# Weights cast by the loading DMA and chained by landings, block 0's values in the next chunk, attention's first loads issued in the projection stage

### What is the reference?

```python
def _layer(x, norm_w, w_in, q_gain, k_gain, sinks, w_branch, w_out, rel_bias):
    xn = _rmsnorm(x, norm_w)                                # x: (2, 8320, 1024) with pad and meta rows
    proj = jnp.einsum('bld,dp->blp', xn, w_in)              # w_in: (1024, 5376)
    qa, ka, va, za, qbq, kbk, vbv, zb, gates = jnp.split(proj, SPLIT_POINTS, axis=-1)
    oa = stick_breaking(qa, ka, va)                         # 8 heads x 64, causal over all keys
    ob = sliding_window_gqa(qbq, kbk, vbv, ...)             # 8 q heads, 2 kv heads, window 128
    branches = jnp.stack([oa * silu(za), ob * silu(zb)], axis=2)
    y = jnp.einsum('blgc,gcd->blgd', branches, w_branch)
    g = sigmoid(gates.reshape(b, lp, 2, 1024))
    return x + jnp.einsum('bld,de->ble', jnp.sum(g * y, axis=2), w_out)
```

### What was edited?

Every weight of `w_in` is now loaded by a DMA of GpSimd's queue that reads float32 and writes bf16 straight into its place; the staging buffers, VectorE's casts and their semaphore `w_rdy` are gone. The K, V and QB weights come as rows (two slabs of 128 rows, 512 columns: runs of 2 KB) instead of 128-column slabs (runs of 512 B). The first loads are chained by semaphores on what has landed. The feature weights have 8 buffers instead of 3 and are first loaded in chunks 6 to 13. Block 0's value group moves into chunk 1, with an own place in `vo`; chunk 1's squares begin on half of its activations, and `sumsq(2)` comes after its second value group. Some tiles of `phase_sb` are allocated over the place of `xs`, so that its constants, its first three key chunks and its first queries are loaded while the features are still computed.

```diff
+        with nc.sbuf_tensor("xs", [128, 2, 8 * 512], F32) as xs:
+            T.xs = xs
+        keep = lambda name, shape, dtype: gst.enter_context(nc.sbuf_tensor(name, shape, dtype))
+        T.KT = keep("b_KT", [128, NK, 4 * 512], BF16)
+        T.QT = keep("b_QT", [128, 2, 4 * 256], BF16)
+        T.cb = keep("b_cb", [128, 256], BF16)
+        T.cs2 = keep("b_cs2", [128, 512], BF16)
...
-        NW, NT = 3, 3
+        NT = 8
-        wst = sb("wst", [128, NW, 8 * 128], F32)
...
         def sync_prog(e):
-            for i in range(4):
-                load_w(i)
-            for i in range(4, 8):
-                load_w(i)
+            e.dma_start(out=cview(xs, 0), in_=...[:, :, 0:128]).then_inc(ld_xs[0], 16)
+            e.wait_ge(ld_w[1], 16)
+            for h in range(2):
+                e.dma_start(out=cview(xs, 1)[:, 4 * h:4 * h + 4, :],
+                            in_=...[:, 4 * h:4 * h + 4, tok0[1]:tok0[1] + ntok[1]]).then_inc((ld_x1, ld_xs[1])[h], 16)
+            e.wait_ge(ld_w[5], 16)
             load_x(2)
...
-            for i in range(14, len(wcols)):
-                load_w(i)
+            e.wait_ge(xw_rdy, NC)
+            e.wait_ge(sq_rdy, 4 * NC)
+            e.dma_start(out=T.cb[:], in_=T.cst[:, 0:256]).then_inc(T.ld_c2, 16)
+            e.dma_start(out=T.cs2[:], in_=T.cst2[:, :]).then_inc(T.ld_c2, 16)
             for i in range(4):
                 e.wait_ge(st_k[i], 16 * NC)
+            for u, (lo, n) in enumerate(((5, 4), (1, 4), (0, 1))):
+                e.dma_start(out=T.KT[:, u, :]..., in_=T.kt_d[:, :, lo * 128:(lo + n) * 128]...).then_inc(T.ld_k[u], 16)
+            e.wait_ge(st_fo[0], 16 * 4)
+            e.dma_start(out=T.QT[:, 0, :]..., in_=T.qt_d[:, :, 0:256]...).then_inc(T.ld_q[0], 16)
...
         def pool_prog(e):
+            def load_w(i, dst, done):
+                e.dma_start(out=dst, in_=...[:, :, wcols[i]:wcols[i] + 128]).then_inc(done, 16)
+            def load_f(f):
+                if f >= NT:
+                    e.wait_ge(grp_rdy, grp[("F", f - NT, 3)] + 1)
+                load_w(W_F + f, wtv[f % NT], ld_f[f % NT])
+            def load_rows(c0, dst, i, done):
+                e.dma_start(out=dst[:, 2 * i:2 * i + 2, :], in_=...[:, 2 * i:2 * i + 2, c0:c0 + 512]).then_inc(done, 16)
+            for i in range(4):
+                load_rows(C_KA, Wkv, i, ld_w[i])
+            e.wait_ge(ld_x1, 16)
+            for i in range(4):
+                load_rows(C_VA, Wvv, i, ld_w[4 + i])
             for c in range(NC):
+                if c == 1:
+                    load_w(W_B, Wkbv, ld_w[W_B])
+                    load_w(W_B + 1, Wvbv, ld_w[W_B + 1])
+                if c == 2:
+                    for i in range(4):
+                        load_rows(C_QB, Wqv, i, ld_w[W_Q + i])
+                if 6 <= c < 6 + NT:
+                    load_f(c - 6)
...
             for f in range(NF):
...
+                if f + NT < NF:
+                    load_f(f + NT)
...
         def pe_prog(e):
-                    if c == 0:
-                        e.wait_ge(w_rdy, pp + 1)
+                    if c == 0 and pp == 0:
+                        for i in range(4):
+                            e.wait_ge(ld_w[i], 16)
-                    if pp == 0 and c + 1 < NC:
+                    if pp == (3 if c == 0 else 0) and c != 1 and c + 1 < NC:
                         sumsq(c + 1)
...
+                    for i in range(4, 8):
+                        e.wait_ge(ld_w[i], 16)
+                    group(("V", 0, 0), 512, [(cview(xw, 0)[:, kc, 0:128], Wvv[:, kc, :]) for kc in range(8)])
+                for bl in range(n // 128):
+                    group(("V", c, bl), 512, ...)
+                    if c == 1 and bl == 1:
+                        sumsq(2)
...
         def dve_prog(e):
-            def cast_w(i, dst):
-                e.wait_ge(ld_w[i % NW], 16 * (i // NW + 1))
-                e.tensor_copy(out=dst, in_=kc_view(wst[:, i % NW, :], 8)).then_inc(w_rdy, 1)
...
         def act_prog(e):
-            for c in range(2):
-                if c == 1:
-                    e.wait_ge(ld_w[2], 16)
-                e.dma_start(out=cview(xs, c), in_=...).then_inc(ld_xs[c], 16)
...
 def phase_sb(nc, T):
-            e.dma_start(out=cb[:], in_=T.cst[:, 0:256]).then_inc(ld_c2, 16)
-            e.dma_start(out=cs2[:], in_=T.cst2[:, :]).then_inc(ld_c2, 16)
             for b, bt in enumerate(batches):
-                if bt["first"]:
+                if bt["first"] and b:
                     load_q(bt["ip"])
...
-                    if s == ch["s0"]:
+                    if s == ch["s0"] and b:
                         load_k(ch["A"])
```

More of the change, by code:

```diff
@@ L20 @@
 NEG = -30000.0
+NK = 4
 C_QA, C_KA, C_VA, C_ZA, C_QB, C_KB, C_VB, C_ZB, C_G = 0, 512, 1024, 1536, 2048, 2560, 2688, 2816, 3328
@@ L56, in build_program @@
         T.sem = lambda name: gst.enter_context(nc.semaphore(name))
+        with nc.sbuf_tensor("xs", [128, 2, 8 * 512], F32) as xs:
[5 more added lines that the diff above has]
+        T.cs2 = keep("b_cs2", [128, 512], BF16)
+        T.Oacc = keep("b_Oacc", [128, 1024], F32)
+        T.m = keep("f_m", [128, 1024], F32)
+        T.base = keep("b_base", [128, 512], F32)
+        T.rest = keep("rest", [128, 256], BF16)
+        T.ld_c2 = T.sem("ld_c2")
+        T.ld_q = [T.sem("ld_q%d" % i) for i in range(2)]
+        T.ld_k = [T.sem("ld_k%d" % i) for i in range(NK)]
         phase_in(nc, T)
@@ L128, in phase_in @@
         ld_xs = [T.sem("ld_xs%d" % i) for i in range(2)]
-        ld_w = [T.sem("ld_w%d" % i) for i in range(NW)]
+        ld_w = [T.sem("ld_w%d" % i) for i in range(14)]
+        ld_f = [T.sem("ld_f%d" % i) for i in range(NT)]
+        ld_x1 = T.sem("ld_x1")
         cst_rdy, esk_rdy = T.sem("cst_rdy"), T.sem("esk_rdy")
         sq_rdy, psr_rdy, rl_rdy, r_rdy, xw_rdy, xwo_rdy = (T.sem(n) for n in ("sq_rdy", "psr_rdy", "rl_rdy", "r_rdy", "xw_rdy", "xwo_rdy"))
-        w_rdy = T.sem("w_rdy")
         grp_rdy, ev_dve, ev_act = T.sem("grp_rdy"), T.sem("ev_dve"), T.sem("ev_act")
@@ L166, in phase_in @@
                 count_group(("K", c, pp), "d")
-            for bl in range(ntok[c] // 128):
-                count_group(("V", c, bl), "a")
+            for c2 in ((), (0, 1))[c] if c < 2 else (c,):
+                for bl in range(ntok[c2] // 128):
+                    count_group(("V", c2, bl), "a")
             if c >= 1:
@@ L235, in out_unit @@
                             in_=obo[:, k % 2, :].rearrange("p (i t) -> p i t", i=4)).then_inc(st_ob[k % 2], 16)
[L236 removed]
+            def load_w(i, dst, done):
+                e.dma_start(out=dst, in_=T.w_in.rearrange("(kc p) c -> p kc c", p=128)[:, :, wcols[i]:wcols[i] + 128]).then_inc(done, 16)
+            def load_f(f):
[3 more added lines that the diff above has]
+            def load_rows(c0, dst, i, done):
+                e.dma_start(out=dst[:, 2 * i:2 * i + 2, :], in_=T.w_in.rearrange("(kc p) c -> p kc c", p=128)[:, 2 * i:2 * i + 2, c0:c0 + 512]).then_inc(done, 16)
+            for i in range(4):
[3 more added lines that the diff above has]
+                load_rows(C_VA, Wvv, i, ld_w[4 + i])
+            for c in range(NC):
+                if c == 1:
[6 more added lines that the diff above has]
+                    load_f(c - 6)
                 if c >= 1:
@@ L243, in pool_prog @@
                     e.dma_start(out=T.kt_d[pp, :, tok0[c]:tok0[c] + ntok[c]], in_=kto[:, pp, 0:ntok[c]]).then_inc(st_k[pp], 16)
[L244 to L247, removed]
+                for c2 in ((), (0, 1))[c] if c < 2 else (c,):
+                    for bl in range(ntok[c2] // 128):
+                        blk = tok0[c2] // 128 + bl
+                        e.wait_ge(ev_act, evno[grp[("V", c2, bl)]])
+                        at = bl if c2 else 3
+                        e.dma_start(out=T.v_d[:, blk * 512:(blk + 1) * 512], in_=vo[:, at, :]).then_inc(st_v[at], 16)
                 if unit_of(c) is not None:
@@ L331, in pe_prog @@
                         logits(k, 1)
[L332 to L337, removed]
                 if c == 0:
@@ L340, in pe_prog @@
                 if c == 1:
-                    e.wait_ge(w_rdy, W_Q)
+                    for i in range(4, 8):
+                        e.wait_ge(ld_w[i], 16)
+                    group(("V", 0, 0), 512, [(cview(xw, 0)[:, kc, 0:128], Wvv[:, kc, :]) for kc in range(8)])
+                for bl in range(n // 128):
+                    group(("V", c, bl), 512, [(xv[:, kc, bl * 128:(bl + 1) * 128], Wvv[:, kc, :]) for kc in range(8)])
+                    if c == 1 and bl == 1:
+                        sumsq(2)
+                    if bl in (2, 3) and k is not None:
+                        values(k, bl - 2)
+                if c == 1:
+                    e.wait_ge(ld_w[W_B], 16)
+                    e.wait_ge(ld_w[W_B + 1], 16)
                 group(("KB", c), 256, [(Wkbv[:, kc, :], xv[:, kc, 256:512]) for kc in range(8)])
@@ L351, in pe_prog @@
                     if c == 4:
```

(81 more changed lines are left out.)

42 lines of the change are left out of this document (15 added, 27 removed).

### Where does the old version spend its time?

One profiled execution on the slowest core, in us unless ns is written; L12 is line 12 of the kernel. 1 busy time (PEld: TensorE's weight loads), 2 busy tenths in 40 slices (PEclk: granted clock), 3 DMA queues, 4 the chain that ended last, 5 costly groups with the idle time before them and its releaser, 6 DMA issues.

```text
span 1862.9 us, 38908 instructions; the slowest of 8 cores (1843.6 to 1862.9 us)
## 1 busy us (share of the span) xinstructions
PE 1688.6 (91%) x14192; PEld 740.5 (40%) x14192; DVE 556.6 (30%) x832; ACT 1399.9 (75%) x1681; POOL 366.9 (20%) x515
## 2 busy tenths in 40 slices
PE   1899999988999688899999999999989999999996
PEld 0344444433344233433344344444333343434445
DVE  1546666655101012122123141232122140312212
ACT  1356656542433289999999999999999999999991
POOL 0222222222233220011031030220001030212222
PEclk9899999999999869999999999999999999999999
DMA  6773544423454256455477474775435475657794
GB/s 169 218 220 112 175 139 145 136 63 103 138 156 144 72 155 143 126 133 119 131 191 149 123 152 139 168 154 145 131 96 130 125 152 153 142 147 136 170 197 91
DMA packets 273829, 264.90 MB, mean 142 GB/s; under 512 B 102160, under 2 KB 232336, under 8 KB 273520
## 3 DMA queue, kind: packets, MB, share of 16 engines
q1 hardware_dynamic: 166512, 176.38, 32.6%
q0 software_dynamic: 104336, 83.13, 22.5%
q10 hardware_dynamic: 2800, 2.91, 0.5%
HBM read 241.13 MB, written 42.21 MB: 152 GB/s over the span
## 4 chain that ended last, share of the span: by engine, by line
PE 28%; ACT 24%; issue 10%; DMA 1%; DVE 1%; ACTq 0%; POOL 0%; SPq 0%; POOLq 0%; DVEq 0%
ACT b_LW L1356 18%; PE b_Z L1019 9%; PE b_Z L1093 6%; ACT b_LW L1349 6%; PE b_Z L1053 4%; PE b_Z L1113 3%; PE b_Z L1104 3%; PE b_Z L1062 1%; PE b_Z L1024 1%; DMA b_V<-v_d 0%; PE b_Z L1073 0%; ACT L1351 0%; DMA b_KT<-kt_d 0%; DVE b_base L1288 0%; ACT L1342 0%
## 5 line engine op out<-in xcount | busy, mean ns | idle before, releaser
L1349 ACT ACTIVATE b_LW<-b_Z 128x1024 bf16<-128x1024 f32 (+1 forms) x592 | 544.4, 975 | 42.0 <-PE b_Z L1019 21.4
L1356 ACT ACTIVATE b_LW<-b_Z 128x1024 bf16<-128x1024 f32 (+1 forms) x592 | 522.0, 975 | 15.3 <-PE b_Z L1062 15.0
L1019 PE MATMUL b_Z<-b_QT,b_KT 64*128 64x256 bf16 (+1 forms) x4736 | 415.5, 273 | 86.5 <-ACT b_LW L1349 36.9
L1019 PEld LDWEIGHTS b_Z<-b_QT,b_KT 64*128 64x128 bf16 x4736 | 161.3, 95 | 373.9 <-issue 365.1
L1062 PE MATMUL b_Z<-b_LW,b_cb 128*128 128x512 bf16 (+1 forms) x1184 | 294.2, 371 | 0.0
L66 PE MATMUL ps<-xwo,wt 128*128 128x512 bf16 x896 | 203.2, 388 | 14.6 <-DVE fo L529 6.7
L1279 DVE CAST b_CS<-b_Z 128x512 bf16<-128x512 f32 (+1 forms) x127 | 79.2, 624 | 327.8 <-PE b_Z L1053 327.8
L1093 PE MATMUL b_Z<-b_LW,b_V 128*64 128x256 bf16 (+1 forms) x2368 | 162.0, 281 | 7.1 <-DMA b_V<-v_d 5.3
L955 POOL TENSOR_TENSOR f_mg<-f_m 128x512 bf16<-128x512 f32 (+1 forms) x40 | 41.8, 1048 | 604.3 <-DVE f_m L1246 604.3
L1281 DVE TENSOR_TENSOR b_CS<-b_Z,b_base 128x512 bf16<-128x512 f32 x152 | 105.0, 691 | 132.9 <-PE b_Z L1053 132.9
L1062 PEld LDWEIGHTS b_Z<-b_LW,b_cb 128*128 128x128 bf16 x1184 | 92.1, 98 | 127.0 <-issue 59.8
(11 more groups left out here) (103 smaller groups left out, 1439.8 us busy)
## 6 DMA issues: line engine op xcount, KB each, us to landing
b_KT<-kt_d SPq DMA_DIRECT2D x138, 512.0 KB, 4.5
b_V<-v_d SPq DMA_DIRECT2D x69, 512.0 KB, 5.1
xs<-hT SPq DMA_DIRECT2D x15, 2048.0 KB, 14.0
wst<-w_in SPq DMA_DIRECT2D x42, 512.0 KB, 5.1
f_wr<-w_br POOLq DMA_DIRECT2D x37, 256.0 KB, 6.8
v_d<-vo POOLq DMA_DIRECT2D x65, 128.0 KB, 3.7
kt_d<-kto POOLq DMA_DIRECT2D x64, 128.0 KB, 2.0
g_d<-fo POOLq DMA_DIRECT2D x64, 128.0 KB, 2.2
```

The source lines that it names most:

```text
L1019: ins = e.matmul(z[:, c0 + lo:c0 + 256], lhsT=KT[rh * 64:(rh + 1) * 64, sl, pp * 512 + j * 128:pp * 512 + (j + 1) * 128], rhs=QT[rh * 64:( ...
L1349: e.activation(out=cols(LW[:, s % RS, x * 1024:(x + 1) * 1024], 2, half), in_=cols(first_pass_bank(x), 2, half), func=AF.Softplus).then_in ...
L1356: e.activation(out=cols(LW[:, s % RS, x * 1024:(x + 1) * 1024], 2, half), in_=cols(second_pass_banks(s)[:, x * 1024:(x + 1) * 1024], 2, ha ...
```

### How long did it take before?

| what | us |
| --- | --- |
| median of 3 runs (lowest, highest) | 1861.23 (1860.93, 1896.9) |
| profiled execution, its own time | 1864.44 |
| its span on the slowest core (all cores: 1843.6 to 1862.9) | 1862.9 |
| TensorE busy in matmuls | 1688.6 (91%) |
| ScalarE busy | 1399.9 (75%) |
| VectorE busy | 556.6 (30%) |

### What was predicted before the run?

TensorE was taken to bound the projection stage, so time could only come from its holes. Start 20, features 5 and attention 7 sum to 32 us of 1861, giving 1829 us, likely between 1817 and 1846.

### Faster or slower?

The kernel now needs 1.5% less time.

| kernel | us, median (lowest, highest) | ratio to the kernel before, 95% interval |
| --- | --- | --- |
| before | 1861.88 of 4 runs (1860.93, 1896.9) | |
| changed | 1833.88 of 4 runs (1831.3, 1834.83) | 0.9849 (0.983 to 0.9868) |

The change made the kernel 28 us (1.5%) faster. In what follows, executions in which one die ran disturbed are left out of ratios and times.

A forecast was written before the change was run, and what follows sets the result against it.

The forecast's parts named there:

- Start, first half: Start: chunk 1's activations would land at 21 to 22 us, its first key group begin at 35 to 36 us.
- Start, second half: Start, up to chunk 2's sum: 17 us, plus 5.6, less about 2, would give 20 us.
- That gives 17 us: Start: the gain from chunk 1's first key group coming at 35 to 36 us instead of 52.5 us.
- the 5.6: Start: TensorE's wait of 5.6 us for chunk 2's squares, counted as gained.
- less about 2: Start: about 2 us taken off the gain for block 0's value group, now behind.
- The later waits of this part: Features, after the first group: waits said to hang on stores and left as they are, with no gain counted.
- The 5 us that were forecast: Passage to the features: the 3.3 us cast wait and slow first group (3.6 against 1.9 us) go, 5 us.
- the 7 us: Passage to attention: with its first loads done ahead, the scores start with the block, 7 us.
- a shorter change of block, which I had said would stay: Passage to attention: the wait for the last stores and the change of block were to stay, with no gain.
- Attention itself is not touched: Attention after its first scores: no change of time was counted.
- The slower side: Stores wait behind converting loads, 3 us per chunk: 50 us, ending at 1880 us; slower by over 2%: 0.04.

The follow-up runs named there:

- the experiment: The changed kernel with each feature weight from the 9th on loaded just ahead of a feature's four stores instead of just behind; 1843.7 to 1847.1 us.

### Why was the prediction right in its total and wrong in two of its terms?

The forecast was 1829 us (1817 to 1846), most likely less than 2% faster, from 20 us at the start, 5 at the features and 7 at attention. Measured were 1833.9 us, 1.5% faster. The total is near by luck: the start brought 10 us less than forecast, and 8 us in the features and 2 at attention came that were not in the sum.

**The main cause.** The 28 us are four things of similar size, all holes of TensorE outside its full stretches: about 10 us by the first QB group (the query projection behind chunk 4), because chunk 1's activations now land before the value weights and no cast of them stands ahead of its norm; 3.5 us at the passage to the features; 10 us inside the features, 8 of them because the stores of one feature no longer stand behind a weight load; 9 us at the passage to attention. The chunks take 1 us and attention about 2 us more. The strongest of them as one single edit is the order of the feature weights and the stores: with each weight load put back ahead of the four stores, and nothing else changed, the features took 221.6 us instead of 210.3 (220.0 before the change) and the kernel 1843.7 to 1847.1 us instead of 1831.3 to 1834.8.

**Start, first half: right.** The prediction had chunk 1's activations at 21 to 22 us and its first key group at 35 to 36 us. The trace has 22.4 and 35.4 us on the slowest core, and 36.2 us as the mean of the cores. Half of the 16 us gained hangs on one wait: with the value weights no longer held back for the activations, chunk 1 began at 44.0 us, against 52.0 before. The other half goes with the casts, as the prediction had it: from the landing of chunk 1's activations to its first key group it took 23 us before, with VectorE waiting 5.3 us for the last value weights to cast, and 13 us in the changed kernel and in the one without that wait, which both have no casts. This half is read from traces; no kernel had the casts put back alone.

**Start, second half: the mis-sized term.** "That gives 17 us, plus the 5.6, less about 2 ...: 20 us" took the hole of 5.6 us before chunk 2's sum as gone. By the first QB group only 9.9 us were left. The DMA engines were busy at 0.95 or more of their time from 10 to 50 us, and I counted only the bytes ahead of chunk 1, not those ahead of chunks 2 and 4. Chunk 2's activations land at 43 to 47 us, and chunk 4's, asked for at some 61 us together with 2 MB of QB weights, at 77 to 83 us. ScalarE stands in front of their squares with the value evictions behind them, and TensorE waits for these 2.0 to 7.2 us (mean 4.9). With the KB and VB weights loaded a little later and the QB weights a chunk later, chunk 4's activations landed at 67 to 74 us, this wait was gone, and the first QB group came at 114.6 us, against 119.6 to 121.8 in three kernels with the start untouched; the start then gives 17 us. The KB and VB weights alone brought chunk 2's activations 4 to 5 us forward but not chunk 2's beginning (61.0 us). The 2.5 us before chunk 2 stayed; its sum, inverse root and norm follow the second value group in TensorE's order, which was not tried in another place.

**Features: the step that failed.** "The later waits of this part hang on stores, and I leave them" saw the right waits and drew the wrong end from them. The stores were late for a reason that the change takes away: a 512 KB weight load was asked for just ahead of them, so that the first of them landed after 4.1 to 5.4 us instead of 2.2 to 2.4, and TensorE waited 2.0 to 3.3 us for the eviction behind it. With the load put back ahead of them, on GpSimd's queue, it landed after 3.9 to 4.2 us and TensorE waited 2.6 to 2.9 us; 0.9 us of that is GpSimd's issue of the load. The Trainium skill, "DMA: Bandwidth & Descriptors", section "Queues, rings and completion order", says that the semaphore increment of a transfer lands only after every earlier write of that DMA engine, across its queues. The traces agree: the load was on SyncE's queue before and the stores on GpSimd's, and on every core the first store behind such a load landed 0.3 to 0.4 us after the load, as it did with both on GpSimd's queue. The 5 us that were forecast for the first group and its wait did come (3.5 us of wait and order, and the group at 1.9 instead of 3.6 us).

A hole can cost more than its length: the group of eight matmuls behind the 4.1 us wait took 3.57 us, at a granted clock of 0.50 (1.2 instead of 2.4 GHz), and the one behind the 2.6 us wait 1.89 us, at full clock. The Trainium skill, "TensorE: Matmul & The Clock Gate", section "What's actually happening", says that the slow state is the default and that activity releases it; the row behind the 4.1 us wait agrees.

**Attention: right in kind, 2 us short.** The passage became 8.8 us shorter, from 16.8 to 8.0 us, for a forecast of 7. The early loads themselves are worth 5.9 us: with these loads issued at the start of attention's own block again, the passage took 13.9 us. The 8.1 us between first load and first scores, from which the 7 us came, was the row of the slowest core; another core had 5.8 us (638.4 to 644.2). The other 2.9 us are a shorter change of block, which I had said would stay; its cause is open. "Attention itself is not touched" may be off by 2 us: 1208.7 against 1206.4 us, and 1206.1 us with the loads back in attention's block; single cores spread over 10 us or more, so this is not settled.

**The slower side that did not come.** I had feared key and value stores stuck behind the 42 converting loads on GpSimd's queue. From the first QB group to the second, four chunks took 89.4 us before and after; from there to the third, with four feature weights loaded among them, 90.0 against 89.4 us: 0.6 us, not 3 us per chunk.

**Runs of 2 KB: nothing.** With slabs of 128 columns for the K, V and QB weights, chunk 1 began at 37.1 instead of 36.2 us and the kernel took 1830.4 to 1837.1 us, no slower than the 1831.3 to 1834.8 of the changed kernel. The Trainium skill, "DMA: Bandwidth & Descriptors", section "Specifications", gives 512 B as the least size for the full rate. The slabs are written in pieces of 256 B, and here that cost about 1 us in each landing (8.9 to 12.4 against 8.1 to 11.3 us) and nothing in the end.

### What carries over to other kernels?

- When the DMA engines are full, list what is asked for before each piece that an engine will wait for, for the second and fourth piece of work as well as for the first. Weights that are needed late must not travel with activations that are needed soon: moving the QB weights a chunk back, with the KB and VB weights moved a little, gave 5 to 7 us here.
- A small store whose landing frees a buffer should be issued ahead of a large load, also when the load has another queue. Each feature's load put behind its four stores was worth 11 us in all.
- If a wait "hangs on stores", ask what they travel behind, before leaving it out of the sum.

### What did the runs show of the hardware that I had not expected?

- Four stores of 128 KB each, issued right behind a weight load of 512 KB, let the eviction behind them begin only 4 to 5 us after issue on either queue of the load (SyncE's before, 4.9 us; GpSimd's in the experiment, from 420.24 to 424.47 us, 4.2 us), against 2.4 us with the load behind them. On all eight cores the first store landed 0.3 to 0.4 us after the load ahead of it, on either queue.
- A converting load (float32 read, bf16 written, GpSimd's queue) of a 512 KB slab took 4.6 to 5.0 us from issue to landing among the features (the medians of the eight cores, mean 4.8), the plain load of the same slab on SyncE's queue before 4.2 to 4.6 us (mean 4.4), and GpSimd 0.9 us to issue. So conversion and the other queue together cost about 0.4 us of landing time here; no run tells them apart.
- The change of block takes 7.5 us from the last feature matmul to attention's first instruction after the change, and took 10.3 us before on the core with number 1, with the same stores at its end.
